# One layer of a streaming encoder on one core: q and k turned inside the v projection, own scores a unit later, and vector work moved between stages

## The chip, the cores and the metric

The kernel runs on one core of a Trainium2 chip. The metric is the device time of one execution in microseconds (us). TensorE (PE) multiplies matrices and transposes, VectorE (DVE) works on rows, ScalarE (ACT) evaluates functions and copies, GpSimd (POOL) issues gathers of single table rows, and SyncE (SP) issues the plain transfers. Each engine works through its own instructions in the order in which they are written and meets the others at semaphores.

## The reference

One layer, on 256 rows of a new stream (the prompt) and on 8 running streams of 16 frames each with 128 past rows (the sample). Cut to what matters:

```
def trunk_layer(x, past, ...):
    h = x @ w_in                                    # q, k, v of both kinds of heads
    o_diff = diff_attention(...)                    # 8 heads: two softmaxes, one subtracted from the other
    o_sb = stick_breaking_attention(...)            # 8 heads: exp(log_sigmoid(z) + suffix sums)
    x = layer_norm(ALPHA * x + concat(o_diff, o_sb) @ w_out)
    x = layer_norm(ALPHA * x + peer_ffn(x))
    return x, new_rows                              # k and v rows are outputs too

def peer_block(xb, w_q, subkeys, u_tab, v_tab):
    q = xb @ w_q                                    # 8 heads x 2 halves of 128
    ...                                             # the 16 best of 128 x 128 experts for each token and head
    u = u_tab[eidx]
    act = gelu(einsum('nd,nhkd->nhk', xb, u)) * softmax(top)
    return einsum('nhk,nhkd->nd', act, v_tab[eidx])
```

The model width is 2048; `u_tab` and `v_tab` have 16384 rows of 2048 each.

## The kernel before

There are three blocks of 128 tokens: block 0 is the sample, blocks 1 and 2 are the prompt. Every engine's program is written out by hand, stage by stage, and its order is the order in the code; semaphores such as `w_used` (a unit of weights has been multiplied) or `rows_copied` tie the engines together.

**Sample heads.** For each of eight heads TensorE projects q and k rows (`project_rows`, eight units, L1221 to L1223) and v rows (`project_v0`, four units, L1236 to L1238). Each weight is split into a rounded part (`round_w` on ScalarE, L842 and L845) and a rest (`low_w` on VectorE, L1665 and L1670), so that a unit is three matmuls for each of its two or four slices. ScalarE copies the rows out (`copy_rows`, L853), TensorE transposes them (`turn_rows`, L1247), ScalarE copies the transposed q and k (`copy_qk0`, L864 to L868), and TensorE makes the scores of the tokens among themselves (`own_scores0`, L1303 and L1305), those against the past (`stream_scores`, L1315; `past_scores`, L1323), the transposed weights (`turn`, L1351) and the values (`values0`, L1364 and L1368). Parts of head h stand between the units of the projection of head h + 1, in the table `among`:

```
own_scores0(h)
among = {0: streams[0:3], 1: streams[3:6], 2: streams[6:8], 4: [partial(past_scores, h)]}
...
project_rows(h + 1, among)
project_v0(h + 1)
turn_rows(h + 1)
```

On ScalarE (`attend0`) a head is: roundings, `copy_weights`, `exp_scores` (L901), `copy_outputs` (L929), `soften` (L908 and L910), `exp_sticks` (L914, waits for VectorE's L1760), and the copies for the next head.

**Sample block, then prompt.** The sample block gets its output projection, norm, queries and choices of experts. From then on gathers of `peer_u` rows (L761, one for each choice and head, of 128 tokens) feed VectorE's dots (L1965); a dot counts up a common number i, and tables say how far the dots have come at which place. In the eight prompt heads (`attend1`, 45.40 us each on TensorE) this is `DOTS_BY_HEAD`; three buffers serve the gathers there.

**Prompt output projection.** SyncE loads 16 pieces of `w_out` into a ring of four buffers (L605 for the first two, L616), TensorE multiplies them (L1411). VectorE normalises the heads' outputs (`normalise`, L1785 and L1787) and adds the residuals in four parts (`add_residual`, L1801), with dots in between by `DOTS_TO_RESIDUALS`; after the norm TensorE transposes its rows (L1428).

**Experts of the prompt.** Queries and choices follow (`dots_and_choice`). TensorE multiplies all rows with all of `u_tiles` (128 tiles, L1606); from tile 70 on, VectorE picks single results by token (`hot_token`, L2007), with dots in between, first of all `DOTS_BEFORE_HOT`. The last phase multiplies with all of `peer_v` (L1629) for the prompt, while gathers of `peer_v` rows (L776) and VectorE's adds (L2023) serve the sample; dots up to `TOGETHER` are done before it.

Of the kernel before, what the change touches and what calls it, by code (L numbers as in the profile page):

```python
# [37 lines left out]
H = 8  # L38
# [35 lines left out]
TOGETHER = H * K + 56  # L74
# [5 lines left out]
S_SLOTS = 3  # L80
S_BANKS = 5

FIRST_SLOTS = (4, 0, 1)
DOTS_BY_HEAD = (11, 20, 29, 38, 47, 58, 69, 80)
DOTS_BESIDE_HEADS = DOTS_BY_HEAD[-1]
DOTS_TO_RESIDUALS = (88, 94, 100, 106)
DOTS_TO_CHOICE = 128
DOTS_WITH_CHOICE = 6

CHOICE_HEADS = {2: 2, 4: 3}  # L90
DOTS_BEFORE_HOT = DOTS_TO_CHOICE + 3 * DOTS_WITH_CHOICE
# [76 lines left out]
def build(nc, x_t, x_rows, w_heads, kd_cache, ks_cache, vd_cache, vs_cache, w_out, lam_vecs, subln,  # L168
# [3 lines left out]
    with ctx:  # L172
# [124 lines left out]
        wq_slot = w_slot[4:6] + spare  # L297

# [172 lines left out]
        def _(sp):  # L471
# [131 lines left out]
            sp.wait_ge(w_used, 2 * ALL_UNITS)  # L603
            for i in range(2):
                sp.dma_start(wq_slot[i], w_out[4 * OUT_ORDER_1[i][0] + OUT_ORDER_1[i][1]])\  # L605
                  .then_inc(ring_loaded[i], 16)
            sp.dma_start(x1[:, 1:3, :], x_rows[:, 1:3, :]).then_inc(rows_loaded[1], 16)
            sp.dma_start(ln_rows[:, :, :], ln1).then_inc(ln_loaded, 16)
            sp.wait_ge(values_done, 2 * H)
            for s in stored:  # L610
                sp.wait_ge(s, 16 * H)
            for i in range(2, 16):
                if i >= RING:
                    sp.wait_ge(wo_used[1], i - RING + 1)
                chunk, g = OUT_ORDER_1[i]
                sp.dma_start(wq_slot[i % RING], w_out[4 * chunk + g]).then_inc(ring_loaded[i % RING], 16)  # L616
            for i in range(16):
# [4 lines left out]
                sp.dma_start(wq_slot[i % RING], w_q[i]).then_inc(ring_loaded[i % RING], 16)  # L622
# [42 lines left out]
        def _(pool):  # L665
# [84 lines left out]
            def gather_u(i):  # L750
# [5 lines left out]
                elif slot in FIRST_SLOTS:  # L756
                    pool.wait_ge(query_done[0], 16)
                    pool.wait_ge(rows_stored, 32 * H)
                else:
                    pool.wait_ge(w_used, 2 * ALL_UNITS)  # L760
# [63 lines left out]
        def _(act):  # L824
# [107 lines left out]
            def attend0(h):  # L932
                ahead, later = h + 1 < H, h + 2 < H
                if ahead:
                    round_w(h + 1, 8)
                    round_w(h + 1, 9)

                act.wait_ge(pastT_scored, h + 1)
                act.activation(pastT, pastT_ps, ACT.Copy).then_inc(pastT_copied, 1)
                if ahead:  # L940
                    round_w(h + 1, 10)
                    round_w(h + 1, 11)
                if h > 0:
                    copy_weights(0, h - 1)
                exp_scores(0, h)
                if h > 0:
                    copy_outputs(0, h - 1)
                soften(0, h)
                if later:
                    round_w(h + 2, 0)  # L950
                    round_w(h + 2, 1)
                exp_sticks(0, h)
# [5 lines left out]
                if ahead:  # L958
                    copy_v0(h + 1)
                    copy_qk0(h + 1)  # L960
                if later:
                    for u in range(4, 8):
                        round_w(h + 2, u)
            def attend1(h):
# [196 lines left out]
            for j, upto in enumerate((3, 5, 7, HOT_AT[0] // A_CHUNK)):  # L1161
                gate_numerators(1, j)
                for c in range(dense, upto):
                    activate_dense(c)
# [4 lines left out]
            active = [H]  # L1169
# [35 lines left out]
        def _(pe):  # L1205
# [22 lines left out]
            def project_v0(h):  # L1228
# [1010 lines left out]
```

## Time and profile before

| | |
|---|---|
| device time, median of 3 runs | 2592.82 us (2585.07 to 2596.6) |
| the profiled execution's own time | 2593.99 us |
| its span, first to last instruction | 2592.2 us |
| TensorE busy | 2409.0 us (93%) |
| VectorE busy | 1470.9 us (57%) |
| ScalarE busy | 416.4 us (16%) |
| GpSimd busy | 629.9 us (24%) |
| mean granted TensorE clock | 0.961 |
| mean rate of all transfers | 353 GB/s |

The sample heads lie at 0 to 275 us, the prompt heads at 472 to 790, the prompt's output projection at 790 to 970, the `u_tiles` phase at 1092 to 1677 and the value phase from there to 2556.

### The profile page before, as it was taken

The page shows a single profiled execution, that of the slowest core. Times are in us where ns is not written, and L with a number is a line of the kernel's source. Part 1 is how long each engine was busy: PE and PEld are TensorE (multiplying, and loading weights), DVE is VectorE, ACT ScalarE, POOL GpSimd, SP SyncE. Part 2 cuts the span into 40 slices and gives each one's busy share as a digit, 9 for nine tenths or more (in the row PEclk, how much of TensorE's full clock was granted, in tenths as well). Part 3 has the DMA queues.
Part 4 walks back from the last instruction along what each step waited for, and adds up shares of the span by engine and source line. Part 5 has one row for each costly group of instructions (what it writes and reads, how often), then busy time and mean ns, then how long its engine had stood idle before and what let it go on. Part 6 is the DMA issues. An engine that isn't in the chain of part 4 may idle for free.

```text
span 2592.2 us, 27989 instructions
## 1 busy us (share of the span) xinstructions
PE 2409.0 (93%) x11450; PEld 1713.5 (66%) x11450; DVE 1470.9 (57%) x2390; ACT 416.4 (16%) x734; POOL 629.9 (24%) x464
## 2 busy tenths in 40 slices
PE   6988999999998769988999889999999999999994
PEld 5877669888884338888999789944444444444441
DVE  6455214487765876579108769055545555455558
ACT  6455211131222010101003223000000000000001
POOL 1000000232323323012001411034433444344331
PEclk9788999999999879999999999999999999999997
DMA  9676776799999889499999999899999999999995
GB/s 372 228 261 218 302 246 240 288 369 356 369 388 392 361 348 401 157 412 414 353 318 354 378 421 352 311 399 419 413 416 416 402 412 399 397 410 418 372 412 212
DMA packets 153151, 914.23 MB, mean 353 GB/s; under 512 B 15936, under 2 KB 18112, under 8 KB 53440
## 3 DMA queue, kind: packets, MB, share of 16 engines
q1 hardware_dynamic: 87456, 482.51, 48.5%
q0 software_dynamic: 56064, 404.78, 38.8%
q10 hardware_dynamic: 9504, 25.17, 2.5%
q8 instruction: 90, 1.47, 0.2%
q14 instruction: 37, 0.30, 0.0%
HBM read 886.18 MB, written 26.21 MB: 352 GB/s over the span
## 4 chain that ended last, share of the span: by engine, by line
PE 47%; DMA 35%; DVE 9%; POOL 4%; issue 3%; ACT 2%; SPq 0%; DVEq 0%; POOLq 0%; ACTq 0%
DMA scratch<-peer_v,idx_v 24%; PE bank L1606 14%; PE bank L1278 9%; PE bank L1438 7%; DVE scratch L2023 5%; DMA cache<-u_tiles 5%; PE bank L1293 4%; DMA arena<-peer_u,idx_u 3%; PE bank L1589 3%; PE bank L1411 2%; POOL scratch L776 2%; POOL arena L761 2%; PE bank L1221 1%; DMA ln_rows<-u_tiles 1%; DMA arena<-w_heads 1%
## 5 line engine op out<-in xcount | busy, mean ns | idle before, releaser
L1965 DVE CUSTOM_DVE_ANT_0 arena<-arena,x 128x2048 f32<-128x2048 f32 x208 | 474.6, 2286 | 130.7 <-DMA arena<-peer_u,idx_u 130.6
L2023 DVE SCALAR_TENSOR_TENSOR scratch<-scratch,gate 128x2048 f32<-128x2048 f32 x112 | 263.3, 2351 | 377.1 <-DMA scratch<-peer_v,idx_v 376.9
L761 POOL DMA_INDIRECT arena<-peer_u,idx_u x208 | 280.0, 1346 | 686.1 <-DVE dots L1965 653.7
L776 POOL DMA_INDIRECT scratch<-peer_v,idx_v x112 | 227.9, 2035 | 457.4 <-DVE scratch L2023 446.5
L1606 PE MATMUL bank<-scratch,cache 128*128 128x128 f32 x2048 | 241.2, 278 | 30.0 <-DMA cache<-u_tiles 30.0
L1606 PEld LDWEIGHTS bank<-scratch,cache 128*128 128x128 f32 x2048 | 236.0, 194 | 32.5 <-DMA cache<-u_tiles 32.5
L1606 PE MATMUL bank<-scratch,ln_rows 128*128 128x128 f32 x2048 | 237.6, 276 | 15.4 <-DMA ln_rows<-u_tiles 13.5
L1606 PEld LDWEIGHTS bank<-scratch,ln_rows 128*128 128x128 f32 x2048 | 232.4, 192 | 17.7 <-DMA ln_rows<-u_tiles 15.7
L1629 PE MATMUL bank<-ln_rows,scratch 128*128 128x512 f32 x512 | 230.1, 592 | 0.7 <-ACT scratch L1100 0.7
L1629 PE MATMUL bank<-cache,scratch 128*128 128x512 f32 x512 | 230.0, 592 | 0.0
L1629 PE MATMUL bank<-cache,arena 128*128 128x512 f32 x512 | 230.0, 592 | 0.0
L1629 PE MATMUL bank<-ln_rows,arena 128*128 128x512 f32 x512 | 230.0, 592 | 0.0
L1278 PE MATMUL bank<-arena 128*128 128x256 f32 x1024 | 222.6, 379 | 0.7 <-ACT cache L1028 0.7
L1278 PEld LDWEIGHTS bank<-arena 128*128 128x128 f32 x1024 | 194.5, 190 | 27.7 <-issue 1.3
L1629 PEld LDWEIGHTS bank<-ln_rows,scratch 128*128 128x128 f32 x512 | 97.2, 190 | 122.9 <-issue 122.0
L1629 PEld LDWEIGHTS bank<-ln_rows,arena 128*128 128x128 f32 x512 | 97.3, 190 | 122.5 <-issue 122.5
L1629 PEld LDWEIGHTS bank<-cache,scratch 128*128 128x128 f32 x512 | 97.3, 190 | 122.5 <-issue 122.2
L1629 PEld LDWEIGHTS bank<-cache,arena 128*128 128x128 f32 x512 | 97.3, 190 | 122.5 <-issue 122.5
L2007 DVE TENSOR_SCALAR masks<-iota_row,scratch 128x128 f32<-128x128 f32 x256 | 71.2, 278 | 148.8 <-ACT scratch L1117 146.5
L1042 ACT ACTIVATE gelu<-dots 128x16 f32<-128x16 f32 x16 | 3.5, 218 | 869.7 <-DVE dots L1965 598.6
L1965 DVE CUSTOM_DVE_ANT_0 scratch<-scratch,x 128x2048 f32<-128x2048 f32 x48 | 109.8, 2288 | 52.3 <-DMA scratch<-peer_u,idx_u 52.3
L1411 PE MATMUL bank<-arena 128*128 128x512 f32 x256 | 120.3, 627 | 14.5 <-DMA arena<-w_out 13.2
(246 smaller groups left out, 2850.8 us busy)
## 6 DMA issues: line engine op xcount, KB each, us to landing
arena<-w_heads SPq DMA_DIRECT2D x96, 1024.0 KB, 8.8
ln_rows<-u_tiles SPq DMA_DIRECT2D x64, 1024.0 KB, 7.5
cache<-u_tiles SPq DMA_DIRECT2D x64, 1024.0 KB, 7.2
ln_rows<-peer_v SPq DMA_DIRECT2D x64, 1024.0 KB, 9.3
cache<-peer_v SPq DMA_DIRECT2D x64, 1024.0 KB, 9.2
arena<-w_out SPq DMA_DIRECT2D x24, 1024.0 KB, 9.0
arena<-w_q SPq DMA_DIRECT2D x24, 1024.0 KB, 4.9
scratch<-w_out SPq DMA_DIRECT2D x8, 1024.0 KB, 9.7
```

What stands on the lines that cost most here:

```text
L761: pool.indirect_dma_start(out=u_row[slot], out_offset=None, in_=peer_u, in_offset=bass.IndirectOffsetOnAxis(ap=idx_u[:, p % 2, k:k + 1], a ...
L776: pool.indirect_dma_start(out=v_row[slot], out_offset=None, in_=peer_v, in_offset=bass.IndirectOffsetOnAxis(ap=idx_v[:, q % 2, k:k + 1], a ...
L1278: mm = pe.matmul(out, w_ring[n // 2 % W_RING][:, d * P:(d + 1) * P], xT[1][:, d, :], start=(d == 0), stop=(d == DT - 1))
L1293: mm = pe.matmul(out, xT[1][:, t, b * P:(b + 1) * P], w_ring[n // 2 % W_RING][:, cols], start=(t == 0), stop=(t == DT - 1))
L1411: mm = pe.matmul(out[:, :], mixedT[grp][:, ((g + 2) % 4) * 4 + e, i * P:(i + 1) * P], slot[:, e * 512:(e + 1) * 512], start=(g == 0 and e ...
L1438: mm = pe.matmul(bank[4 + i][:, c * n:(c + 1) * n], slot[:, t * P:(t + 1) * P], x1T[grp][:, t, :], start=(t == 0), stop=(t == DT - 1))
L1589: pe.matmul(bank[1 + n // 4 % 2][:, n % 4 * P:(n % 4 + 1) * P], hot[:, slot, 0, :], hot[:, slot, 1, :], start=True, stop=True).then_inc(ho ...
L1606: mm = pe.matmul(bank[3 + c % S_BANKS][:, t % A_CHUNK * P:(t % A_CHUNK + 1) * P], tile[t % RING][:, d * P:(d + 1) * P], x1T_block1[:, d, : ...
L1629: mm = pe.matmul(bank[4 * b + j][:, :], coefs[b], tile[at % RING][:, j * 512:(j + 1) * 512], start=(t == 0), stop=(t == TILES - 1), skip_g ...
L1965: dve.tensor_tensor_reduce(u_row[slot], u_row[slot], x1[:, 0 if p < H else 2, :], 1.0, 0.0, ALU.mult, ALU.add, dots[:, p % 2, k:k + 1]).th ...
L2007: dve.tensor_scalar(hot[:, slot, 0, :], iota_row[:, :], by_pick[:, 1, n:n + 1], None, ALU.is_equal)\
L2023: dve.scalar_tensor_tensor(out=residual2, in0=v_row[slot], scalar=coef[:, GROUPS_DENSE + q, k:k + 1], in1=residual2, op0=ALU.mult, op1=ALU ...
```

## The change

In the sample heads, `turn_rows` moves behind the third of the four v units, `own_scores0` behind the first unit of the next head's projection, and all that follows in `among` by one unit. ScalarE's copies of rows and of transposed q and k go ahead of `exp_sticks`, and some roundings move. SyncE waits for four units fewer before the first two loads of `w_out` and puts these into two buffers of the projection weights; two gathers that fill the same buffers later now wait until TensorE has used them. The tables of dots have other numbers: seven more in heads 0 to 6, seven fewer in head 7, 23 instead of 26 between the norm of the heads and the last residual, two instead of six with each choice and 14 behind the last one, and four more before the value phase.

```
-TOGETHER = H * K + 56
+TOGETHER = H * K + 60
+PICKS_AT = 11
-DOTS_BY_HEAD = (11, 20, 29, 38, 47, 58, 69, 80)
+DOTS_BY_HEAD = (12, 22, 32, 42, 52, 64, 76, 80)
-DOTS_TO_RESIDUALS = (88, 94, 100, 106)
+DOTS_TO_RESIDUALS = (87, 92, 97, 103)
-DOTS_WITH_CHOICE = 6
+DOTS_WITH_CHOICE = 2
-DOTS_BEFORE_HOT = DOTS_TO_CHOICE + 3 * DOTS_WITH_CHOICE
+DOTS_BEFORE_HOT = DOTS_TO_CHOICE + 20
...
+        def ring_slot(n):
+            return w_slot[2 + n] if n < 2 else wq_slot[(n + 2) % RING]
...
-            sp.wait_ge(w_used, 2 * ALL_UNITS)
+            def load_out12(i):
+                chunk, g = OUT_ORDER_1[i]
+                sp.dma_start(ring_slot(i), w_out[4 * chunk + g]).then_inc(ring_loaded[i % RING], 16)
+            sp.wait_ge(w_used, 2 * ALL_UNITS - 4)
             for i in range(2):
...
+            sp.wait_ge(w_used, 2 * ALL_UNITS)
+            for i in range(2, RING):
+                load_out12(i)
             sp.wait_ge(values_done, 2 * H)
...
-                    pool.wait_ge(w_used, 2 * ALL_UNITS)
+                    pool.wait_ge(wo_used[1], slot - 1)
...
                 if ahead:
                     round_w(h + 1, 8)
                     round_w(h + 1, 9)
+                    round_w(h + 1, 10)
...
-                    round_w(h + 1, 10)
                     round_w(h + 1, 11)
                 if h > 0:
                     copy_weights(0, h - 1)
+                if later:
+                    round_w(h + 2, 0)
                 exp_scores(0, h)
+                if later:
+                    round_w(h + 2, 1)
                 if h > 0:
                     copy_outputs(0, h - 1)
                 soften(0, h)
-                if later:
-                    round_w(h + 2, 0)
-                    round_w(h + 2, 1)
-                exp_sticks(0, h)
                 if ahead:
                     copy_rows(h + 1)
                 if later:
                     round_w(h + 2, 2)
                     round_w(h + 2, 3)
                 if ahead:
+                    copy_qk0(h + 1)
+                exp_sticks(0, h)
+                if ahead:
                     copy_v0(h + 1)
-                    copy_qk0(h + 1)
...
+                    if c == PICKS_AT:
+                        activate(H)
                     activate_dense(c)
...
-                own_scores0(h)
-                among = {0: streams[0:3], 1: streams[3:6], 2: streams[6:8], 4: [partial(past_scores, h)]}
+                among = {0: [partial(own_scores0, h)], 1: streams[0:3], 2: streams[3:6], 3: streams[6:8],
+                         5: [partial(past_scores, h)]}
                 if h > 0:
-                    among[3] = [partial(turn, 0, h - 1)]
-                    among[5] = [partial(values0, h - 1, 0)]
-                    among[6] = [partial(values0, h - 1, 1)]
+                    among[4] = [partial(turn, 0, h - 1)]
+                    among[6] = [partial(values0, h - 1, 0)]
+                    among[7] = [partial(values0, h - 1, 1)]
                 project_rows(h + 1, among)
-                project_v0(h + 1)
-                turn_rows(h + 1)
+                project_v0(h + 1, {2: partial(turn_rows, h + 1)})
```

Line numbers of the changed kernel are 9 to 17 higher. On TensorE, at the end of a sample head before the change: the last v matmul (L1238), the four transposes (L1247), the own scores (L1303, L1305), and the first unit of the next projection (L1221 to L1223) with the first stream scores (L1315, L1316) behind it.

```order
L1238 MATMUL bank<-arena_rounded,x_high 128x256
L1247 MATMUL bank<-ident,scratch 128x128 x4
L1303 MATMUL bank<-scratch 128x128 x2
L1305 MATMUL bank<-scratch 128x128
L1221 MATMUL bank<-w_high,x_high 128x512
L1222 MATMUL bank<-w_high,arena_rounded 128x512
L1223 MATMUL bank<-arena_rounded,x_high 128x512
L1221 MATMUL bank<-w_high,x_high 128x512
L1222 MATMUL bank<-w_high,arena_rounded 128x512
L1223 MATMUL bank<-arena_rounded,x_high 128x512
L1315 MATMUL bank<-scratch,cache 128x2x16
L1316 MATMUL bank<-scratch,cache 128x16
```

The transposes after the change (L1263), with the last v matmul of the third unit ahead (L1252) and the start of the fourth behind:

```order
L1251 MATMUL bank<-arena_rounded 128x256
L1252 MATMUL bank<-arena_rounded,x_high 128x256
L1263 MATMUL bank<-ident,scratch 128x128 x4
L1250 MATMUL bank<-arena_rounded,x_high 128x256
L1251 MATMUL bank<-arena_rounded 128x256
L1252 MATMUL bank<-arena_rounded,x_high 128x256
```

And the own scores after the change (L1319, L1321), behind the fourth v unit (it ends with L1252) and the first unit of the next projection:

```order
L1252 MATMUL bank<-arena_rounded,x_high 128x256
L1235 MATMUL bank<-w_high,x_high 128x512
L1236 MATMUL bank<-w_high,arena_rounded 128x512
L1237 MATMUL bank<-arena_rounded,x_high 128x512
L1235 MATMUL bank<-w_high,x_high 128x512
L1236 MATMUL bank<-w_high,arena_rounded 128x512
L1237 MATMUL bank<-arena_rounded,x_high 128x512
L1319 MATMUL bank<-scratch 128x128 x2
L1321 MATMUL bank<-scratch 128x128
```

So 12 matmuls of 256 columns now stand between the transposes and the end of the v projection, and six of 512 columns between that and the own scores.

On ScalarE in the same part of a head, before: `soften` (L910), two roundings (L842), `exp_sticks` (L914), the row copy (L853), two roundings, and the copies of v (L859) and of transposed q and k (L864 to L868).

```order
L910 ACTIVATE scratch<-scratch 128x256
L842 ACTIVATE arena_rounded<-arena 128x1024 x2
L914 ACT_TABLE_LOAD
L914 ACTIVATE scratch<-scratch 128x256
L853 ACTIVATE scratch<-bank 128x512
L842 ACTIVATE arena_rounded<-arena 128x1024 x2
L859 ACTIVATE scratch<-bank 128x256
L864 ACTIVATE scratch<-bank 64x128
L866 ACTIVATE scratch<-bank 64x128
L868 ACTIVATE scratch<-bank 128x384
```

After (`soften` L919, row copy L862, roundings L851, q and k copies L873 to L877, `exp_sticks` L923, v copy L868):

```order
L919 ACTIVATE scratch<-scratch 128x256
L862 ACTIVATE scratch<-bank 128x512
L851 ACTIVATE arena_rounded<-arena 128x1024 x2
L873 ACTIVATE scratch<-bank 64x128
L875 ACTIVATE scratch<-bank 64x128
L877 ACTIVATE scratch<-bank 128x384
L923 ACT_TABLE_LOAD
L923 ACTIVATE scratch<-scratch 128x256
L868 ACTIVATE scratch<-bank 128x256
```

The row copy and the copies of q and k have moved ahead of `exp_sticks`.

On SyncE at the end of the prompt heads, before: the stores of head 7's k and v (L511, L515) and the loads for the output projection.

```order
L511 DMA kd_out<-scratch 128x256
L511 DMA ks_out<-scratch 128x256
L515 DMA v_out<-scratch 128x512
L605 DMA arena<-w_out 128x2048 x2
L607 DMA x<-x_rows 128x4096
L608 DMA ln_rows<-ln 128x4096
L616 DMA scratch<-w_out 128x2048 x2
```

After:

```order
L516 DMA kd_out<-scratch 128x256
L516 DMA ks_out<-scratch 128x256
L520 DMA v_out<-scratch 128x512
L610 DMA arena<-w_out 128x2048 x2
L615 DMA x<-x_rows 128x4096
L616 DMA ln_rows<-ln 128x4096
L610 DMA arena<-w_out 128x2048 x2
```

The order is the same; the buffers of the loads and what each waits for are other ones.

## Rows read from the trace of the kernel before

**Rows 1.** The page, part 2: granted TensorE clock in 40 slices, in tenths.

```profile
PEclk9788999999999879999999999999999999999997
```

**Rows 2.** TensorE's waits over the span: us in total, times, longest.

```profile
PE bank L1428 <- DVE x L1830: 23.9, 8, 22.4
PE bank L1303 <- ACT scratch L868: 16.7, 8, 2.5
...
PE bank L1411 <- DVE arena L1787: 13.1, 1, 13.1
...
PE bank L1247 <- ACT scratch L853: 9.3, 6, 3.7
```

**Rows 3.** TensorE's timeline, 120 to 143 us: start, us, instruction, idle before, releaser.

```profile
120.27 0.39 PE L1222 MATMUL bank<-w_high,arena_rounded 128*128 128x512 f32 x1
...
129.23 0.28 PE L1236 MATMUL bank<-arena_rounded,x_high 128*128 128x256 f32 x1
...
136.28 0.66 PE L1247 MATMUL bank<-ident,scratch 128*128 128x128 f32 x4 [1.13 <-ACT scratch L853]
139.41 1.03 PE L1303 MATMUL bank<-scratch 128*128 128x128 f32 x4 [2.47 <-ACT scratch L868]
...
141.09 0.63 PE L1222 MATMUL bank<-w_high,arena_rounded 128*128 128x512 f32 x1
```

**Rows 4.** Windows by sample head; columns: length, busy us by engine, PEclk, DMA share, GB/s.

```profile
36.30:66.90 30.60, 23.91 (x142) 20.93 (x143) 22.82 (x27) 22.34 (x31) 0.67 (x1) 0.91 1.03 405
...
207.60:246.70 39.10, 35.49 (x183) 31.56 (x183) 18.62 (x24) 19.48 (x31) 1.23 (x2) 0.76 0.66 223
246.70:275.50 28.80, 27.63 (x183) 24.95 (x182) 13.43 (x19) 14.55 (x25) 1.23 (x2) 0.96 0.46 160
sum 239.20, PE 213.34 PEld 190.40 DVE 129.22 ACT 134.64 POOL 8.04; mean PE 30.48 PEld 27.20 DVE 18.46 ACT 19.23 POOL 1.15
```

**Rows 5.** ScalarE's timeline, 130 to 139 us.

```profile
130.01 0.42 ACT L910 ACTIVATE scratch<-scratch 128x256 f32<-128x256 f32 x1
...
135.33 0.42 ACT L914 ACTIVATE scratch<-scratch 128x256 f32<-128x256 f32 x1 [1.69 <-DVE scratch L1760]
...
138.28 0.26 ACT L864 ACTIVATE scratch<-bank 64x128 f32<-64x128 f32 x1
```

**Rows 6.** SyncE's queue at the end of the prompt heads.

```profile
788.46 0.33 SPq L515 DMA_DIRECT2D v_out<-scratch  x1
788.83 1.13 SPq L605 DMA_DIRECT2D arena<-w_out  x2
```

**Rows 7.** TensorE's timeline, 786 to 962 us.

```profile
799.38 1.19 PE L1411 MATMUL bank<-arena 128*128 128x512 f32 x1 [9.68 <-DMA arena<-w_out]
...
958.61 1.12 PE L1428 MATMUL bank<-ident,x 128*128 128x128 f32 x4 [22.39 <-DVE x L1830]
```

**Rows 8.** Prompt heads: window of head 0, VectorE's waits, its timeline at head 7.

```profile
471.90:517.30 45.40, 45.40 (x223) 40.23 (x223) 29.36 (x37) 10.10 (x24) 14.43 (x11) 1.00 0.90 348
...
DVE expo_sum L1934 <- ACT expo L1035: 6.2, 2, 3.2
...
789.74 1.14 DVE L1706 SCALAR_TENSOR_TENSOR scratch<-masks,slopes,bank 128x256 f32<-128x256 f32 x2 [3.09 <-PE bank L1340]
```

**Rows 9.** VectorE's timeline, 780 to 960 us.

```profile
848.22 3.35 DVE L1785 RECIPROCAL arena<-arena 128x512 f32<-128x512 f32 x1
...
864.42 2.28 DVE L1965 CUSTOM_DVE_ANT_0 arena<-arena,x 128x2048 f32<-128x2048 f32 x1
...
952.57 1.28 DVE L1801 SCALAR_TENSOR_TENSOR x<-x,bank 128x512 f32<-128x512 f32 x2
```

**Rows 10.** Windows of the `u_tiles` phase and of the value phase, columns as in rows 4.

```profile
1092.00:1246.00 154.00, 131.44 (x1120) 128.04 (x1120) 125.81 (x392) 16.55 (x21) 32.00 (x26) 0.99 1.00 411
1246.00:1372.00 126.00, 125.43 (x1123) 125.43 (x1124) 0.00 (x0) 5.37 (x9) 0.00 (x0) 1.00 0.92 325
...
1677.00:2556.00 879.00, 879.00 (x2048) 388.88 (x2048) 474.26 (x314) 5.42 (x10) 344.96 (x207) 1.00 1.00 404
```

More of the change, by code:

```diff
@@ L600, in _ @@
                 store_v(h)
-            sp.wait_ge(w_used, 2 * ALL_UNITS)
+            def load_out12(i):
+                chunk, g = OUT_ORDER_1[i]
+                sp.dma_start(ring_slot(i), w_out[4 * chunk + g]).then_inc(ring_loaded[i % RING], 16)
+            sp.wait_ge(w_used, 2 * ALL_UNITS - 4)
             for i in range(2):
-                sp.dma_start(wq_slot[i], w_out[4 * OUT_ORDER_1[i][0] + OUT_ORDER_1[i][1]])\
-                  .then_inc(ring_loaded[i], 16)
+                load_out12(i)
             sp.dma_start(x1[:, 1:3, :], x_rows[:, 1:3, :]).then_inc(rows_loaded[1], 16)
             sp.dma_start(ln_rows[:, :, :], ln1).then_inc(ln_loaded, 16)
+            sp.wait_ge(w_used, 2 * ALL_UNITS)
+            for i in range(2, RING):
+                load_out12(i)
             sp.wait_ge(values_done, 2 * H)
@@ L611, in _ @@
                 sp.wait_ge(s, 16 * H)
[L612 to L616, printed above, removed]
+            for i in range(RING, 16):
+                sp.wait_ge(wo_used[1], i - RING + 1)
+                load_out12(i)
             for i in range(16):
@@ L621, in _ @@
                     sp.wait_ge(query_done[1], i - RING + 1)
-                sp.dma_start(wq_slot[i % RING], w_q[i]).then_inc(ring_loaded[i % RING], 16)
+                sp.dma_start(ring_slot(16 + i), w_q[i]).then_inc(ring_loaded[i % RING], 16)
             def load_tile(t):
@@ L1168, in _ @@
                 load_dense(c)
-            active = [H]
+            active = [H + 1]
             def activate_upto(n):
@@ L1226, in project_rows, with project_v0 @@
                         step()
-            def project_v0(h):
+            def project_v0(h, between={}):
                 if h > 0:
@@ L1239, in project_v0 @@
                     mm.then_inc(w_used, 1)
+                    if u in between:
+                        between[u]()
             def turn_rows(h):
@@ L1464, in project_blocks12 @@
                     pe.wait_ge(residual_ready[1], 2)
-                project_out(1, chunk, g, wq_slot[i % RING])
+                project_out(1, chunk, g, ring_slot(i))
             def mean_of_squares(grp, j):
@@ L1561, in _ @@
                         pe.wait_ge(ring_loaded[m % RING], ((16 + m) // RING) * 16 + 16)
-                        project_query(1, j, i, c, wq_slot[m % RING])
+                        project_query(1, j, i, c, ring_slot(16 + m))
                 for i in range(2):
@@ L1767, in attend0 @@
                 read_scores(0, h)
+                if later:
+                    low_w(h + 2, 0)
                 weigh_probs(0, h)
                 if later:
-                    low_w(h + 2, 0)
                     low_w(h + 2, 1)
@@ L2132, in _ @@
             weigh(H - 1)
-            assert done[0] == DOTS_BEFORE_HOT
+            dots_upto(DOTS_BEFORE_HOT)
             i = DOTS_BEFORE_HOT
```

## The prediction

> **What bounds the kernel now.** I read the granted clock in slices first [rows 1]: TensorE is at or near full speed except in slices 2 to 4, the sample block's head loop, and slices 14 and 15, the prompt blocks' output projection. TensorE's waits over the whole span [rows 2] then give the prices: 16.7 us before the sample block's own scores (L1303), 9.3 before its turns (L1247), 13.1 before L1411 and 22.4 of 23.9 before L1428, all behind ScalarE or VectorE. TensorE works nearly all the rest, so a gain has to come out of these waits or out of the clock. The timeline of one head [rows 3], the windows by head [rows 4], ScalarE's order in a head [rows 5], and the queues and VectorE around the output projection [rows 6 to 9] say what could go.
>
> **Head loop of the sample block.** Each head has two gaps: 1.13 us before the four transposes of q and k, 2.47 us before the own scores [rows 3]. The first comes because ScalarE's copy of the projected rows (L853) stands behind `exp_sticks` (L914), which waits 1.69 us for VectorE; the second because the transposed rows must be copied too, and TensorE restarts on L868 at 139.41 [rows 3]. After the pair a 512-column matmul takes 0.63 us instead of 0.39 [rows 3]. So a head costs its gaps and a stretch at the lower level: the head at 207.6 to 246.7 us has 3.6 us idle, a mean clock of 0.76 and 35.49 busy; the last stretch of the loop, with one gap of 1.17 us, has 0.96 and 27.63 busy for the same 183 matmuls [rows 4].
>
> The change puts the transposes after the third of four v units, and the own scores after the first unit of the next projection. ScalarE's row copy now stands ahead of `exp_sticks`, right behind `soften`, which ends at 130.4 by rows 5. In that head the v units ran from 129.23 to 136.28 − 1.13 = 135.15 [rows 3], so the third ends near 133.7; a copy of 0.6 us behind 130.4 makes it with over 2 us to spare. The three q and k copies (1.1 us together, from 138.28 in rows 5 to the restart at 139.41) then follow a transposition at about 134, and end near 136 against own scores wanted after 135.6 plus one unit of 1.4 us: about 1 us of cover. If either cover failed, a gap of at most the old size would return.
>
> Sum, by the windows of rows 4 (239.2 us for seven stretches): the first is also limited by DMA (405 GB/s) and gets about 5 of its gaps back. The five middle ones sum to 239.2 − 30.6 − 28.8 = 179.8 us. Without gaps each would take what the last was busy, 27.6 (its clock was still 0.96), so 138: −42. The last has one wait of 1.17 and starts at the lower level, −1. Together **−48**. Lower bound of the gain: the gaps alone, 16.7 + 9.3 less that last wait, about −25. Upper: 27.63 × 0.96 = 26.5 a head, −54 with the first. DMA allows it: the head moved 39.1 us × 223 GB/s = 8.7 MB, which in 26.5 us is 329 GB/s, below the 405 of the first stretch.
>
> Short gaps next to a falling clock: where a single gap of 1.17 us was left, the mean clock stayed at 0.96 [rows 4]. The Trainium skill ("TensorE: Matmul & The Clock Gate", "A second HAM failure mode: psum-queue depth-cycling") says that frequent micro-idles between groups of matmuls make the clock oscillate, with a cost at each return. By that rule whatever tiny waits remain would keep the clock low and the gain would be the −25; the row of the last stretch speaks for −48.
>
> **Output weights sooner.** The new wait, four units earlier, frees the first two `w_out` loads. SyncE's queue is in order, and the store of head 7's v stands ahead of them in both kernels: it issued at 788.46, the first load at 788.83 [rows 6]. Its release doesn't change, so TensorE's 9.68 us before L1411 at 799.38 [rows 7] stays: **0**. The next two loads issue earlier, but no wait of TensorE was put down to those. Two gathers of POOL wait for the first two output units instead of for the end of the heads; they feed dots needed only some 40 us later. If that cover is gone, the dots are late by the 10 us from 789 to 799, a part of the next term's bound.
>
> **Dots moved.** Before, head 7 had 3 dots ahead of `weigh_probs` and 8 after, and the normalisation (L1785) started at 848.22 [rows 9]; TensorE waited 13.1 for it [rows 2]. Then 26 dots lay between it and the last residual, which began at 952.57 [rows 9]; TensorE waited 22.4 before L1428 at 958.61 [rows 7], so its projection was done at 936.2. Now head 7 has 1 and 3 dots and the residuals 23. That is 7 dots less at the one place, so the 13.1 goes. 23 dots at (952.57 − 864.4)/26 = 3.4 us are 78; the normalisation (16.2 us, 848.2 to 864.4) would end near 846 and the dots near 924. TensorE would be last, at 936.2 − 13.1 = 923.1, and L1428 would follow 6.0 later (952.57 to 958.61), at 929: −30 if nothing else is late.
>
> But seven dots move into heads 0 to 6. In head 0 POOL ran 11 instructions, nearly all gathers, in 45.4 us, one in 4.1 us, at 0.90 of DMA, while VectorE was busy 29.4 us [rows 8]. So its dots are paced by gathers, not by VectorE, and an extra dot costs about 4.1 us: 29 in all. VectorE's other waits are 6.2 and 3.09 [rows 8], which leave 29 − 9.3 = 19.5 late at head 7. The 9.7 us for `w_out` cover half, so TensorE starts the output projection some 10 us late: L1428 at 929 + 10 = 939, **−20**. Bounds: −30 with no lateness (gathers speed up), −8 with all of it on the path (939 + 10, or a little more).
>
> **Choices and hot tokens.** 25 dots instead of 22 stand between the norm and the first choice, 2 instead of 6 with each choice, and 14 behind the last, plus two more before TensorE's value phase. From 1092 to 1246 us DMA is at 1.00 and 411 GB/s and TensorE idles 22.6 us; from 1246 to 1372 VectorE does nothing, DMA has 325 GB/s, and TensorE idles 0.6 [rows 10]. There are 26 POOL instructions in the first stretch: about 0.9 us a gather, taken from `u_tiles`. The moved dots land in the second stretch, which has 86 GB/s × 126 us = 10.8 MB, ten gathers, to spare; but 14 in a burst again compete. I take **−4** between −10 (ten free) and +3 (a burst that costs as before, with two more dots). The `gate` pick moved before the eleventh group of gelu on ScalarE has 134 us without VectorE as cover.
>
> **Value phase.** TensorE is busy 879.00 of 879.00 us [rows 10]. Four dots fewer there free DMA and VectorE, not TensorE: **−2** at most 3, for the tail.
>
> Sum: −48 − 20 − 4 − 2 = −74 from the profiled execution's own 2594 us (span 2592.2), within 1.2 of the median 2592.8: **2520 us**. With all bounds together 2594 − 97 = 2497 and 2594 − 30 = 2564.
>
> **Rivals.** (a) The clock doesn't recover, though the gaps go: 2594 − 25 − 26 = 2543. For it: waits stay at both ends of the loop, and one pair of gaps a head was enough for 0.76. Against: 0.96 in the last stretch.
> (b) The extra dots eat the prompt block's gain: TensorE stalls in the heads as long as VectorE is late, 20 us and more, and both waits before the norm end as before: 2594 − 48 − 6 = 2540. For it: 45.4 us heads with DMA at 0.90 and more.
> (c) The change doesn't do what it says in the head loop: the row copy now waits less, but another of ScalarE's in-order instructions is late (the rounding of `w_high` ahead of the copy, or `copy_qk0`), and the gap moves one unit on: 2594 − 26 + 6 = 2574. Against: over 2 us and 1 us of cover.
> (d) Slower: in the prompt heads TensorE never waited; if VectorE's lateness opens a gap of some 3 us in each of seven heads, each costs what a pair of gaps cost in the sample loop, 39.1 − 27.6 = 11.5 us: 80 us, against 48 + 6 gained, and the −20 goes too: 2594 − 54 + 80 = 2620. It decides from about five such heads on. Against: a single gap of 1.17 us left the clock at 0.96.
>
> **Chances.** Forecast 0.62, (a) 0.13, (b) 0.13, (c) 0.07, (d) 0.05. The likeliest gives 2520, its own range 2497 to 2545. 8 in 10 needs (a) and (b) too: 2490 to 2560, the low end a little below the summed bounds. The runs differ by 11.5 us, so 0.5%, 13 us, is what can be told from no change. Forecast, (a), (b) and most of (c) are faster: 0.90; same 0.05; slower 0.05.
>
> **What would show it.** In the new profile L1303's and L1247's counterparts should have lost their waits but for the ends of the loop, with a clock above 0.95 in slices 2 to 4 and heads of 26 to 28 us. The first `w_out` load should still come right behind the v store, and TensorE still wait for it (about 10 us, less if it arrives late itself). The wait for the normalisation should be gone, and the one for the residuals near 6. In the prompt heads TensorE should stall 0 to 12 us, with VectorE late by up to 20 at head 7. The prediction is wrong if the granted clock in the head loop stays below 0.9, if the prompt heads' period rises beyond 48 us, or if TensorE idles much more than 22.6 + 0.6 us between 1092 and the first hot token.

## The result, and the profile after

The changed kernel takes 2522.2 us in the median of four runs (2518.5 to 2525.4) beside 2594.7 for the kernel before: a ratio of 0.973, interval 0.9712 to 0.9748. In a later comparison the same kernel took 2522.6, ratio 0.9747 (0.9723 to 0.9771). 2520 had been forecast. The profiled execution has a span of 2519.0 us, 73.2 less than before.

The waits of TensorE over the span (us in total, times, longest) are to be read beside [rows 2]. The transposes (now L1263) wait once, the own scores (L1319) not at all, the longest wait of the norm's transposes (L1443) is 6.7 us instead of 22.4, and the wait for the normalisation has gone. New are the stalls of the prompt heads' `turn` (L1367).

```profile
PE bank L1621 <- DMA cache<-u_tiles: 32.7, 14, 13.0
PE bank L1426 <- DMA arena<-w_out: 15.9, 5, 8.1
PE bank L1621 <- DMA ln_rows<-u_tiles: 13.1, 10, 1.7
...
PE bank L1443 <- DVE x L1847: 8.2, 8, 6.7
PE bank L1367 <- ACT scratch L923: 7.7, 4, 3.6
...
PE bank L1263 <- ACT scratch L862: 3.1, 1, 3.1
```

The page's clock line is at 9 in slices 2 to 4, where [rows 1] had 7, 8 and 8:

```profile
PEclk9999999999999989999999899999999999999997
```

The windows by sample head, from transposes to transposes (columns as in rows 4, whose windows end behind the own scores). A middle head takes 26.28 us at a clock of 1.00, busy throughout; in the kernel before, the five middle ones took 32.4 us at 0.92 to 39.1 at 0.76 ([rows 4] and the fastest, at the end of this text).

```profile
36.30:62.50 26.20, 23.09 (x132) 20.50 (x133) 19.99 (x25) 17.38 (x23) 0.67 (x1) 0.90 1.04 405
...
88.73:115.02 26.29, 26.29 (x183) 24.14 (x182) 18.57 (x24) 19.66 (x31) 1.23 (x2) 1.00 0.93 330
115.02:141.30 26.28, 26.28 (x183) 24.13 (x182) 18.57 (x24) 19.55 (x31) 1.23 (x2) 1.00 0.93 326
...
sum 183.84, PE 180.73 PEld 165.25 DVE 128.64 ACT 131.59 POOL 8.05; mean PE 25.82 PEld 23.61 DVE 18.38 ACT 18.80 POOL 1.15
```

ScalarE's timeline in such a head: row copy (L862), last copy of q and k (L877), then `exp_sticks` (L923).

```profile
113.20 0.58 ACT L862 ACTIVATE scratch<-bank 128x512 f32<-128x512 f32 x1
...
116.25 0.49 ACT L877 ACTIVATE scratch<-bank 128x384 f32<-128x384 f32 x1
...
118.05 0.42 ACT L923 ACTIVATE scratch<-scratch 128x256 f32<-128x256 f32 x1
```

TensorE beside it: transposes at 115.02, own scores at 118.27, 1.5 us after their input was copied.

```profile
115.02 0.60 PE L1263 MATMUL bank<-ident,scratch 128*128 128x128 f32 x4
...
118.27 0.60 PE L1319 MATMUL bank<-scratch 128*128 128x128 f32 x4
```

At the prompt's output projection, SyncE's queue has the order of [rows 6]: the store, then the first loads.

```profile
748.31 0.33 SPq L520 DMA_DIRECT2D v_out<-scratch  x1
748.69 1.47 SPq L610 DMA_DIRECT2D arena<-w_out  x2
```

TensorE there, as in [rows 7], and then VectorE (as in [rows 8, 9]): its first work on the scores of head 7, first normalisation, last residual.

```profile
757.61 10.18 PE L1426 MATMUL bank<-arena 128*128 128x512 f32 x16 [8.05 <-DMA arena<-w_out]
...
886.82 1.11 PE L1443 MATMUL bank<-ident,x 128*128 128x128 f32 x4 [6.72 <-DVE x L1847]
```

```profile
753.01 1.13 DVE L1721 SCALAR_TENSOR_TENSOR scratch<-masks,slopes,bank 128x256 f32<-128x256 f32 x2
...
780.50 3.35 DVE L1802 RECIPROCAL arena<-arena 128x512 f32<-128x512 f32 x1 [0.41 <-ACT arena L1003]
...
880.78 1.28 DVE L1818 SCALAR_TENSOR_TENSOR x<-x,bank 128x512 f32<-128x512 f32 x2
```

**Where the 73.2 us went.** The first matmul of the prompt projection (L1278, now L1294) moved from 442.05 to 390.89, −51.2. The norm's transposes (L1428, now L1443) come at 886.82 instead of 958.61, a lead of 71.8, so the prompt heads and projection gave −20.6. The first value matmul (1676.8 against 1606.05) shows a lead of 70.8, so the expert phase cost +1.0. The rest, to 2592.2 and 2519.0, gave −2.4.

### The profile page after: what moved, and what is told of

Read it like the earlier page. It is cut to its first block, busy times and chain, and to the rows that moved or that the text cites. A ratio compares the mean times of both kernels' runs of the same rounds, so it can differ in the third digit from the quotient of the medians.

```text
span 2519.0 us, 27989 instructions
## 1 busy us (share of the span) xinstructions
PE 2376.4 (94%) x11450; PEld 1689.5 (67%) x11450; DVE 1471.4 (58%) x2390; ACT 415.2 (16%) x734; POOL 624.4 (25%) x464
## 4 chain that ended last, share of the span: by engine, by line
PE 72%; DMA 17%; DVE 7%; issue 2%; ACT 1%; POOL 1%; SPq 0%; DVEq 0%; POOLq 0%
PE bank L1644 34%; PE bank L1621 15%; PE bank L1453 7%; DMA cache<-u_tiles 6%; DMA scratch<-peer_u,idx_u 4%; DMA arena<-peer_u,idx_u 4%; PE bank L1426 3%; PE bank L1604 3%; DMA arena<-w_out 2%; DVE scratch L1982 1%; DVE arena L1982 1%; PE bank L1309 1%; PE bank L1235 1%; PE bank L1294 1%; PE bank L1384 1%
## 5 line engine op out<-in xcount | busy, mean ns | idle before, releaser
L770 POOL DMA_INDIRECT arena<-peer_u,idx_u x207 | 287.5, 1389 | 639.8 <-DVE dots L1982 587.8
L1621 PE MATMUL bank<-scratch,cache 128*128 128x128 f32 x2048 | 239.7, 277 | 32.8 <-DMA cache<-u_tiles 32.7
L1621 PE MATMUL bank<-scratch,ln_rows 128*128 128x128 f32 x2048 | 237.4, 276 | 15.0 <-DMA ln_rows<-u_tiles 13.1
L1294 PE MATMUL bank<-arena 128*128 128x256 f32 x1024 | 222.6, 379 | 0.7 <-ACT cache L1040 0.7
L1294 PEld LDWEIGHTS bank<-arena 128*128 128x128 f32 x1024 | 194.5, 190 | 27.7 <-issue 1.3
L1426 PE MATMUL bank<-arena 128*128 128x512 f32 x288 | 132.9, 617 | 17.2 <-DMA arena<-w_out 15.9
L1054 ACT ACTIVATE gelu<-dots 128x16 f32<-128x16 f32 x16 | 3.5, 217 | 846.8 <-DVE dots L1982 617.2
L1982 DVE CUSTOM_DVE_ANT_0 scratch<-scratch,x 128x2048 f32<-128x2048 f32 x49 | 112.0, 2287 | 51.0 <-DMA scratch<-peer_u,idx_u 50.9
```

The costliest lines, as they stand in the source:

```text
L770: pool.indirect_dma_start(out=u_row[slot], out_offset=None, in_=peer_u, in_offset=bass.IndirectOffsetOnAxis(ap=idx_u[:, p % 2, k:k + 1], a ...
L1294: mm = pe.matmul(out, w_ring[n // 2 % W_RING][:, d * P:(d + 1) * P], xT[1][:, d, :], start=(d == 0), stop=(d == DT - 1))
L1426: mm = pe.matmul(out[:, :], mixedT[grp][:, ((g + 2) % 4) * 4 + e, i * P:(i + 1) * P], slot[:, e * 512:(e + 1) * 512], start=(g == 0 and e ...
L1621: mm = pe.matmul(bank[3 + c % S_BANKS][:, t % A_CHUNK * P:(t % A_CHUNK + 1) * P], tile[t % RING][:, d * P:(d + 1) * P], x1T_block1[:, d, : ...
L1982: dve.tensor_tensor_reduce(u_row[slot], u_row[slot], x1[:, 0 if p < H else 2, :], 1.0, 0.0, ALU.mult, ALU.add, dots[:, p % 2, k:k + 1]).th ...
```

## The experiments

### The head loop

**Only the head loop** (the kernel before with the sample heads' part of the diff, on TensorE, ScalarE and VectorE).

```
+ project_v0(h, between), among, attend0 of ScalarE and VectorE as changed
  tables of dots, loads of w_out, gathers: as before
```

> The kernel before with only the sample heads' part of the change (order of TensorE, ScalarE and VectorE there). Theory: the two gaps of each head and the low clock behind them were worth about 51 us, as the first prompt projection came 51 us earlier in the changed kernel's trace: 2594 - 51 = 2543, and the prompt stages as in the kernel before (13.1 and 22.4 us of waits). Rival: the gaps alone were worth something there (25 us) and the rest of the gain came from the moved dots: 2569.

It took 2543.4 us, ratio 0.980 (0.9776 to 0.9824), the theory's 2543; the kernel before had 2592.2 in this comparison. The prompt's waits are the old ones, some 50 us earlier: normalisation and residuals still hold TensorE (its timeline):

```profile
813.95 16.78 PE L1415 MATMUL bank<-scratch,arena 128*128 128x512 f32 x32 [12.71 <-DVE arena L1792]
909.36 1.11 PE L1432 MATMUL bank<-ident,x 128*128 128x128 f32 x4 [23.69 <-DVE x L1835]
```

So 48.7 us are the head loop's, and the other 20.8 (to the 2522.6 of the changed kernel's later comparison) are the rest's.

**Only the copies** (TensorE's order as before).

```
-among = {0: [own_scores0], 1: streams[0:3], ...}; project_v0(h + 1, {2: turn_rows})
+own_scores0(h); among = {0: streams[0:3], ...}; project_v0(h + 1); turn_rows(h + 1)
```

> The changed kernel, but with TensorE's order of the sample heads as before (transposes behind the whole v projection, own scores right behind them); ScalarE's copies stay ahead of exp_sticks. One gap of about 1.2 us a head should remain, before the own scores, and none before the transposes. Theory: a single short gap leaves the clock near 0.96, as in the last stretch of the kernel before, so a head takes 27.5 to 28.8 us instead of 26.3: 2522 + 8 to + 17, 2530 to 2540. Rival: any gap that comes once a head keeps the clock low as the pair did: heads of 34 us and more, 2570 or so.

It took 2534.9 us, ratio 0.9763 (0.9736 to 0.9789): 12 more than the changed kernel by the medians, though the interval overlaps with that of its second comparison, so the heads' own times decide. TensorE's waits in the sample heads, the wait of one head, and the window behind it:

```profile
PE bank L1319 <- ACT scratch L877: 10.4, 8, 2.2
...
121.27 0.71 PE L1319 MATMUL bank<-scratch 128*128 128x128 f32 x4 [1.17 <-ACT scratch L877]
```

```profile
121.27:149.00 27.73, 26.56 (x181) 24.18 (x182) 18.30 (x23) 19.61 (x31) 1.23 (x2) 1.00 0.92 314
```

There is one gap of 1.17 us a head, and the clock is 1.00 for the whole head. A head costs 27.73 − 26.28 = 1.45 more, the gap and hardly anything else; seven make 10 us. The rival, and the forecast's rival (a), fall. So with the copies moved, TensorE's moves add some 10 us.

**Only TensorE's order** (ScalarE and VectorE as before).

```
 soften(0, h)
+round_w(h + 2, 0); round_w(h + 2, 1); exp_sticks(0, h)
 copy_rows(h + 1)
...
-copy_qk0(h + 1); exp_sticks(0, h); copy_v0(h + 1)
+copy_v0(h + 1); copy_qk0(h + 1)
```

> The changed kernel, but with ScalarE's and VectorE's order of the sample heads as before: the row copy stands behind exp_sticks again, TensorE's order is the new one. Theory: the copy's place on ScalarE is what made the gaps, so a gap of 2 to 2.5 us opens before the transposes, now in the middle of the v projection, and the clock falls behind it: 2522 + 16 for the gaps + 10 to 35 for the clock, 2548 to 2573. Rival: the moves on TensorE alone hide the copies: 2522 to 2526.

It took 2555.6 us, ratio 0.9845 (0.982 to 0.9869): 33 more than the changed kernel, inside the theory's range, though the gap is larger than I had put it, 3.97 us. TensorE's waits in the sample heads, the wait of one head, and the window behind it:

```profile
PE bank L1260 <- ACT scratch L862: 24.8, 7, 4.2
...
128.41 1.11 PE L1260 MATMUL bank<-ident,scratch 128*128 128x128 f32 x4 [3.97 <-ACT scratch L862]
```

```profile
128.41:161.23 32.82, 28.86 (x181) 26.29 (x181) 18.48 (x23) 19.37 (x31) 1.23 (x2) 0.92 0.79 265
```

The transposes now ask for their rows earlier, and ScalarE still hands them over behind `exp_sticks`; so moving TensorE's work alone makes this gap longer than the 1.13 it was [rows 3], while the one before the own scores goes. Of the head loop's 48.7 us, 33 are gone here, so most of the gain rests on ScalarE's order. Two roundings, 2.0 us together, moved with the copies from the place behind `soften`, and parts of VectorE's `low_w` moved too; no run moves the copies alone, so their share within it is open.

**Own scores in their old place**, and what follows them in `among`; the rest as changed.

```
+own_scores0(h)
-among = {0: [own_scores0], 1: streams[0:3], 2: streams[3:6], 3: streams[6:8], 5: [past_scores]}
+among = {0: streams[0:3], 1: streams[3:6], 2: streams[6:8], 4: [past_scores]}
```

> The changed kernel, but with the own scores and all that follows them at the units of before; transposes and copies as in the change. Theory, from the changed kernel's trace: the last copy of q and k ends at 116.74 and the v projection at about 116.85, so the own scores find their input ready without the extra unit and the move of own scores is worth nothing: 2522, within 4. Rival: the cover was needed, and a gap of 0.3 to 1 us a head comes back with a lower clock: 2530 or more.

It took 2522.6 us, ratio 0.9722 (0.9694 to 0.975): no difference. The own scores wait only once, in the first head:

```profile
PE bank L1319 <- ACT scratch L877: 1.2, 1, 1.2
```

### The prompt's output projection

**Loads ahead of the store.**

```
-    store_v(h)                      # for every prompt head
+    if h + 1 < H: store_v(h)
...
     for i in range(2): load_out12(i)
+    store_v(H - 1)
```

> The changed kernel with SyncE's store of head 7's v moved behind the first two loads of output weights, so that these no longer stand behind it. Theory, part one: they then issue some 14 us sooner (at the four units' release), and TensorE's 8.05 us before the first output product goes. Part two: the time hardly moves, 2519 to 2522, since VectorE's dots ahead of the last residual end at 880.78 in the changed kernel, together with TensorE's last product, and they are paced by gathers; the wait before L1443 grows by what was saved. Rival: the 8 us come off the whole, 2514.

It took 2529.6 us, ratio 0.9758 (0.9739 to 0.9776): 7 more than the changed kernel by the medians, though the interval overlaps with that of its second comparison. The rival's gain isn't there. Part one held: SyncE issues the loads 18.6 us ahead of the store.

```profile
732.98 1.13 SPq L610 DMA_DIRECT2D arena<-w_out  x2
751.56 0.34 SPq L520 DMA_DIRECT2D v_out<-scratch  x1
```

TensorE's wait before L1426 is gone, but VectorE gets head 6's last gather late (its timeline) and begins head 7 at 765.89 instead of 753.01:

```profile
763.67 2.29 DVE L1983 CUSTOM_DVE_ANT_0 scratch<-scratch,x 128x2048 f32<-128x2048 f32 x1 [8.73 <-DMA scratch<-peer_u,idx_u]
765.89 1.14 DVE L1722 SCALAR_TENSOR_TENSOR scratch<-masks,slopes,bank 128x256 f32<-128x256 f32 x2
```

and TensorE waits for its weights of head 7 instead:

```profile
776.73 1.51 PE L1368 MATMUL bank<-ident,scratch 128*128 128x128 f32 x6 [17.06 <-ACT scratch L924]
```

8.05 us were bought with 17; from the sample's norm (319.0) to the prompt's (899.7) this profile has 581 us, the changed kernel's 886.8 − 319.1 = 568. The two loads themselves landed 7.2 us after they were issued, by about 741, and so weren't in flight with that gather: GpSimd issued it at 749.70, in the changed kernel at 744.51.

```profile
749.70 3.01 POOL L771 DMA_INDIRECT scratch<-peer_u,idx_u  x1 [2.37 <-DVE dots L1983]
...
744.51 0.94 POOL L770 DMA_INDIRECT scratch<-peer_u,idx_u  x1 [1.79 <-DVE dots L1982]
```

It took 14.0 us to land instead of 6.3. What was issued right behind it, from 751.95 to 753.11, are 6 MB: the rows of x, those of the norm, and the next two pieces of `w_out`. In the changed kernel the gather's rows were in use at 750.79, when SyncE's loads (748.69 to 751.48) had just begun. So the traces suggest that the early loads put the gathers back by some us and that the late one then met the other loads; 2 of its 5 us were there before, as TensorE's `turn` of head 6 came at 732.17 instead of 730.18. No run delays a gather by itself.

**Loads and gathers as before** (buffers, waits of SyncE and GpSimd).

```
-sp.wait_ge(w_used, 2 * ALL_UNITS - 4); ring_slot(i)
+sp.wait_ge(w_used, 2 * ALL_UNITS); wq_slot[i % RING]
-pool.wait_ge(wo_used[1], slot - 1)
+pool.wait_ge(w_used, 2 * ALL_UNITS)
```

> The changed kernel with SyncE's and GpSimd's part as before: the loads of output weights wait for the end of the heads again, in the old buffers, and the two gathers too. Theory: the store of head 7's v holds the first loads in either case, so this part of the change is worth nothing: 2522, within 3. Rival: the earlier third and fourth loads, or the later gathers, are worth some us: 2526 or more, or 2518 or less.

It took 2525.9 us, ratio 0.9753 (0.9729 to 0.9777), beside 2522.6 and 0.9747 for the changed kernel on the same chip: no difference that can be told, and the rival's 2526 isn't excluded.

**The changed kernel again**, on the chip of the kernel above and of the two with fewer dots below.

> The changed kernel once more, unchanged, beside the other three, as their measure: 2522, within 3.

It took 2522.6 us (2515.8 to 2528.0).

**Old table beside the heads.**

```
-DOTS_BY_HEAD = (12, 22, 32, 42, 52, 64, 76, 80)
+DOTS_BY_HEAD = (11, 20, 29, 38, 47, 58, 69, 80)
```

> The changed kernel with the old table of dots beside the prompt heads (80 in all, 11 of them in head 7). Theory: TensorE's stalls of 7.3 us in the heads go, the wait for the normalisation (12.7 to 13.1) comes back, and the 23 dots behind it end later: L1443 comes 10 us later than in the changed kernel, 2532. Rival: the moved dots only moved the wait into the heads, and the table is worth nothing: 2522.

It took 2534.3 us, ratio 0.9785 (0.977 to 0.980): 12 more, where the theory had 10. Only 5.95 of the old 13.1 us come back at the normalisation; the rest shows at the residuals (TensorE's timeline):

```profile
812.45 16.48 PE L1426 MATMUL bank<-arena 128*128 128x512 f32 x32 [5.95 <-DVE arena L1804]
898.49 1.11 PE L1443 MATMUL bank<-ident,x 128*128 128x128 f32 x4 [14.62 <-DVE x L1847]
```

**Old table between the residuals.**

```
-DOTS_TO_RESIDUALS = (87, 92, 97, 103)
+DOTS_TO_RESIDUALS = (88, 94, 100, 106)
```

> The changed kernel with the old table of dots between the residuals (26 instead of 23; the three are missing behind the norm instead). Theory: the last residual comes 3 dots of 3.4 us later less 0.7 of slack, and nothing behind it gives that back: 2522 + 9 = 2531. Rival: three dots fewer ahead of the choices give it back: 2522.

It took 2534.5 us, ratio 0.9791 (0.9771 to 0.9811): 12 more, where the theory had 9, for three dots. The wait before L1443 grew by 11.2:

```profile
902.63 1.11 PE L1443 MATMUL bank<-ident,x 128*128 128x128 f32 x4 [17.91 <-DVE x L1847]
```

**Fewer dots beside the heads**, in the hope of a faster kernel.

```
-DOTS_BY_HEAD = (12, 22, 32, 42, 52, 64, 76, 80)
+DOTS_BY_HEAD = (11, 21, 30, 40, 50, 61, 72, 76)
-DOTS_TO_RESIDUALS = (87, 92, 97, 103)
+DOTS_TO_RESIDUALS = (83, 88, 93, 99)
```

> The changed kernel with four dots fewer beside the prompt heads (76 instead of 80, 72 instead of 76 ahead of head 7) and four fewer up to each residual; the four stand behind the norm instead, where VectorE waits 13.4 and 15.1 us for ScalarE in the changed kernel. Theory: the dots beside the heads are paced by gathers at about 4.1 us each, so VectorE's lateness of 14.5 us at head 7 and TensorE's stalls of 7.3 us in the heads nearly go, and the norm comes 7 us sooner: 2515. Rival: transfers set the pace of the whole stretch, the four gathers cost the same later: 2522.

It took 2534.4 us, ratio 0.978 (0.9753 to 0.9808): 12 more instead of 7 less. The stalls in the heads fell from 7.3 to 3.2 us and the norm's transposes came a little sooner, at 882.94, but from there to the first value matmul it took 735 us, where the changed kernel took 719 and 716: TensorE stopped before the third of four key products. TensorE, and what ScalarE did ahead of its restart:

```profile
996.74 3.78 PE L1465 MATMUL bank<-cache 128*128 128x128 f32 x16 [14.38 <-ACT cache L1031]
```

```profile
995.99 0.22 ACT L1054 ACTIVATE gelu<-dots 128x16 f32<-128x16 f32 x1 [40.63 <-DVE dots L1982]
996.11 1.06 ACT L1031 ACTIVATE cache<-bank 128x512 f32<-128x512 f32 x2
```

The keys need the queries that ScalarE copies (L1031). In ScalarE's program a gelu over 16 dots (`activate(7)`, L1054) stands ahead of the third pair of these copies, and it waits for VectorE's dot number 128, four dots later here. In the changed kernel's second profile the gelu is done in time:

```profile
985.07 2.01 PE L1465 MATMUL bank<-cache 128*128 128x128 f32 x16
```

```profile
979.30 0.21 ACT L1054 ACTIVATE gelu<-dots 128x16 f32<-128x16 f32 x1 [21.06 <-DVE dots L1982]
979.42 0.58 ACT L1031 ACTIVATE cache<-bank 128x512 f32<-128x512 f32 x1
```

The slack was not the 13.4 and 15.1 us for which VectorE waits later, inside the choices. It was the 5 us from this copy's end (980.00) to the key product (985.07), and the gelu came 16.7 us later (995.99 for 979.30).

**Loads ahead of the store and fewer dots, together.**

```
 store_v(H - 1) behind the first two loads; DOTS_BY_HEAD and DOTS_TO_RESIDUALS of "Fewer dots beside the heads"
```

> The changed kernel with the store of head 7's v behind the first two loads of output weights and four dots fewer beside the heads, the two last edits together. Theory: with the loads first, head 6's last gathers land late and VectorE starts head 7 some 5 to 10 us later; the four dots fewer take that back, so the two together give about 2518. Rival: with slack in the heads the early loads are worth their 8 us: 2508.

It took 2536.4 us, ratio 0.9798 (0.9768 to 0.9828), so neither the theory's 2518 nor the rival's 2508. Both stalls stand in its trace:

```profile
774.90 1.51 PE L1368 MATMUL bank<-ident,scratch 128*128 128x128 f32 x6 [19.58 <-ACT scratch L924]
...
1009.90 3.44 PE L1466 MATMUL bank<-cache 128*128 128x128 f32 x16 [11.93 <-ACT cache L1032]
```

No version here beats the changed kernel.

### The choices

**Six dots with each choice.**

```
-DOTS_WITH_CHOICE = 2
+DOTS_WITH_CHOICE = 6
```

> The changed kernel with six dots beside each choice again and two behind the last one instead of 14. Theory, from the traces: a gather costs about 1 us of transfers of u_tiles wherever it stands in this phase, so the place is worth nothing: 2522, within 3. Rival, the prediction's term: spreading them is worth 4 us, so this kernel is slower, 2526 or more.

It took 2528.4 us, ratio 0.9752 (0.9738 to 0.9766). That is 6 above the changed kernel by the medians, but the ratio is close to that of the changed kernel's second comparison (0.9747), and its profiled execution had lost 9 us in the sample's output projection, which the edit doesn't touch. From L1443 to the first value matmul it took 1621.8 − 900.7 = 721 us; the changed kernel's two executions took 719 and 716. Over all profiles here, the kernels with two dots a choice took 716 to 721 (without the two that stopped at the key product), those with six 718, 718 and 721. So the dots' place has no price that can be told. The gate pick that moved on ScalarE has no run of its own.

## Why the prediction was right

The mechanism held in the head loop, the output weights and the prompt's dots; the term of the choices failed. That 2522.2 lies 2 us from 2520 is in part luck: the head loop gave 3 us more than its term, the choices 5 less, and one draw of the clock in the sample's output projection (last section) is worth 9.

**Head loop, −48.** Measured −51.2 in the trace and −48.7 alone. The split holds too: in the windows of seven stretches the idle time fell from 239.2 − 213.3 = 25.9 to 183.8 − 180.7 = 3.1 us, so 22.8 are gaps. The new windows end 2.7 us before the end of the last own scores, where the old ones end, and TensorE is busy in all of that time. With it, TensorE's busy time fell from 213.3 to 183.4, so 30 us are matmuls that run at the upper level now. Of the 52.6 together, 1.5 were lost up to the prompt projection. The heads came out at 26.3, at the upper bound's 26.5, not at the 27.6 taken: the clock of the last stretch had still been 0.96 for the gap before it. As for covers, the row copy was ahead of the transposes by 1.2 us (it ended at 113.20 + 0.58 = 113.78), not by over 2; the copies of q and k had 1.5 us of cover instead of 1.

One step was wrong in its reason: the own scores needed no extra unit. With copies ahead of `exp_sticks` and transposes a unit earlier, the input is ready when the v projection ends (the fourth experiment).

**Output weights, 0.** Right, for the reason given: the loads issue 0.4 us behind the store, and undoing the part changes nothing that can be told. Whether it would be worth something if the queue allowed it was not said; it isn't: with the loads freed the kernel gets no faster, rather slower.

**Dots, −20.** Measured −20.6 in this profile; from the prompt projection to the norm, six profiles with these tables and loads took 494 to 500 us for 516.5, so −16 to −23. Every step was near: VectorE was late at head 7 by 753.0 − (789.7 − 51.2) = 14.5 us for 19.5; TensorE began the projection 757.6 − (799.4 − 51.2) = 9.4 late for 10; the wait for the normalisation went; the last wait is 6.7, little more than the 6.0 that residual and norm take themselves. The extra dots cost (14.5 + 9.3)/7 = 3.4 us each instead of 4.1. TensorE stalled in three heads, 7.3 us in all. Two heads took 50.9 and 50.2 us for 45.4, beyond the 48 that the prediction had named as a sign of being wrong, though the mean of seven was 47.0. The first of them, from one head's scores to the next:

```profile
555.61 0.61 PE L1350 MATMUL bank<-scratch 128*128 128x128 f32 x4
588.93 0.85 PE L1367 MATMUL bank<-ident,scratch 128*128 128x128 f32 x6 [3.56 <-ACT scratch L923]
...
606.46 0.61 PE L1350 MATMUL bank<-scratch 128*128 128x128 f32 x4
```

So stalls of 3.56 and 3.16 us cost 5.45 and 4.77. Each of the two tables alone is worth 12 when it is undone; their sum is above 20.6, presumably since both lead to the one point where dots and products end together.

**Choices, −4.** The step that failed: gathers moved into the second stretch were to use its spare rate. Measured +1.0 in this profile and −2.1 in the changed kernel's second, so 0 by what can be told. TensorE's waits for `u_tiles` are 32.7 + 13.1 us, before 30.0 + 13.5: the transfers only moved. The cover for the three dots more ahead of the choices held, but four more on top cost 14.4 us at one wait, as its slack was 5.

**Value phase, −2.** Measured −2.4: from the first value matmul to the end it took 913.0 us for 915.4, and 916.5 in the kernel with only the head loop.

Against the rivals: (a) fell with the kernel of one gap a head (the copies alone). This also bounds the rule of the Trainium skill ("TensorE: Matmul & The Clock Gate", "A second HAM failure mode: psum-queue depth-cycling"), by which frequent micro-idles make the clock oscillate: the trace agrees with it for the pair of gaps, at 0.76 to 0.92, not for the single one of 1.17 us a head, at 1.00. Of the others, (b) fell with the 20.6 us; (c) would have shown a gap a unit later, and the waits show none; of (d), three heads stalled, for 0.6 to 3.6 us, at a clock of 0.98 over the stage (395 to 760 us), so its point of five such heads was not reached, and a stall cost less than its 11.5 us.

## What to carry to other kernels

Before an instruction is moved on the engine that waits, look at which in-order queue holds up what it waits for: here ScalarE's order carried most of the gain, and TensorE's moves alone kept a third of it. A pair of short gaps may cost more in clock than in time, so price a gap by the stretch behind it. An idle engine's longest wait is not the slack for work put ahead of it; the slack is the distance to the first point where another engine needs it, and it can be far smaller. Such a point can stand on a third engine: here a gelu on ScalarE waited for VectorE's dots, and TensorE's queries stood behind the gelu.

## What the hardware showed unexpectedly

A gap of 1.17 us once a head left the granted clock at 1.00; one gap of 3.97 us gave 0.92; the old pair of 1.13 and 2.47, with 0.66 us of transposes between, gave 0.76 to 0.92 in the five middle heads of the kernel before. The fastest of these:

```profile
140.50:172.90 32.40, 28.80 (x184) 25.93 (x184) 18.98 (x24) 20.01 (x31) 1.23 (x2) 0.92 0.78 266
```

So in these heads less idle time in two pieces cost as much clock as one long piece, or more. The kernel with only the copies has one pair too, of 1.31 and 2.20 us in its first head, and 0.97 in the window behind it. What decides between such values for nearly the same pair is open.

The same code can also get another clock. In the sample's output projection TensorE waits 1.57 us for weights in the changed kernel's profile and 1.22 in that of the kernel with six dots a choice, which is identical up to there; the windows from 225 to 250 us, of the one and of the other:

```profile
225.00:250.00 25.00, 23.75 (x139) 17.54 (x137) 4.67 (x11) 7.08 (x15) 0.56 (x1) 0.97 0.66 261
```

```profile
225.00:250.00 25.00, 24.64 (x98) 17.08 (x99) 4.01 (x10) 5.72 (x13) 0.56 (x1) 0.73 0.41 160
```

The second came 9 us later to the norm's transposes (328.3 against 319.1). Of the eleven profiles with the new head loop, with the own scores at either place, three had 0.73 in this window and came to the prompt projection at 400 to 401 us, eight had 0.95 or more and came there at 390 to 394. Two profiles of this kernel can differ by that with no edit, which is why stages were compared from a mark inside them. What decides here is open too.
